# Sixty-four-wide attention probabilities and the mLSTM output: transposed by VectorE and the scratch instead of TensorE

## The chip, the cores and the metric

The kernel runs on one core of one Trainium2 chip, as one launch. The metric is the device time of a launch in microseconds (us); the median of several runs is compared. All times below are of this kernel on this chip.

## The reference

Two different blocks, each of two layers, on 256 tokens of width 1024, in fp32. The first block mixes retention, chunk attention and differential attention, and ends each layer in a feed-forward network. The change lies in the second block; of its layers this is the part that matters:

```python
u = rmsnorm(h, mix_norm)
z = u @ w_in                        # m_qk, m_v, m_o, m_i, m_f, a_q, a_k, a_v, g_m, g_a
m_qk = silu(causal_dwconv(m_qk, m_conv_w, m_conv_b))
hm = mlstm_chunkwise(mq, mk, mv, ig, lf)               # 4 heads of 256
hm = sigmoid(m_o) * head_rmsnorm(hm, m_out_norm)
aq = head_rmsnorm(a_q, a_q_norm)                        # 16 heads of 64
ak = head_rmsnorm(a_k, a_k_norm)                        # 4 heads of 64
ha = swa_gqa_sinks(aq, ak, av, a_sinks)                 # causal, window of 128
merged = sigmoid(g_m) * (hm @ w_branch_m) + sigmoid(g_a) * (ha @ w_branch_a)
h = h + merged @ w_out
```

and in `swa_gqa_sinks`, for each head and each block of 128 queries against the 256 keys of its own and the previous block:

```python
mx = maximum(max(scores), sink)
pr = exp(scores - mx)
attn = pr / (sum(pr) + exp(sink - mx))
out = attn @ v
```

Ahead of this mixing and behind it each layer has half a SwiGLU network of hidden width 2752, and at its end a gated projection of a second input.

## The kernel before, in words

**Weights and units.** All weights stream from HBM in 778 units of 128 rows by 1024 numbers. SP (SyncE) fetches a unit into `raw` (a ring of 13), ACT (ScalarE) rounds it to the high half `wh` (line 1372, a ring of 10), DVE (VectorE) subtracts to get the low half `wl` (line 1602), and PE (TensorE) multiplies: an fp32 product is three matmuls, high by high, high by low, low by high. Where the activations stand as the stationary operand's columns (features out by rows) a unit is 24 matmuls of 256 columns (lines 2100 to 2102); else 12 of 512 columns (lines 2113, 2117, 2118). These are called dense below.

**The order.** A planner in Python (`Plan`, `plan_block2`) writes one list of steps, and every engine walks that list and does its own part of each step, in that order. In the mixing stage the dense units are woven with side steps (attention, gates, norms, moves). `weave` takes the two lists and a string of digits, `UNITS_AMONG_2`: digit k says how many units follow side step k. There is no scheduler; what stands in the list is what each queue does.

**Attention of the second block.** Heads go in pairs, sixteen heads as eight pairs a layer. Queries are two blocks of 128 (row tiles 0 and 1). Tile 0 sees 128 keys, tile 1 sees 256, so a head has 384 probabilities per partition in `Pn` (four heads in turn). The steps of a pair:

- `aa_s`: PE makes the scores (lines 2234, 2237), DVE takes them out of PSUM with the mask and the row maximum (1989, 1991), ACT takes the exponential with its sum (1558).
- `even`: DVE adds the sink and makes the reciprocal (1742, 1744); ACT scales the probabilities (1384), four instructions.
- `probs_T`, per head: PE transposes three blocks of 128x128 by the identity (2160), ACT copies the bank to `PT` (1447).
- `aa_pv`: PE multiplies by the values (2249, 2251). `o_split` follows for every second pair: ACT and DVE make the halves `ha`.

**The state output.** The mLSTM heads end in `m_fin`, whose last rows are scaled on DVE (1978) into `mo`, two row tiles of 128x1024. Four steps `split` turn them by PE, four 128x128 blocks each (2160); ACT takes the high halves out of PSUM (1375), DVE the low halves (1668), into `hm`. The units of `branch_m` read `hm` and wait for the last of these steps (`t_m`).

**The scratch way.** Elsewhere the kernel already transposes without PE: DVE transposes 32x32 blocks of a tile into a staging tile (step `block`, lines 1607 and 1628), SP writes it to DRAM by four DMAs (`out`, line 1190, into `moved`), reads it back with the blocks permuted (`back`, line 1194), and then ACT copies it (`copy`), or ACT and DVE make its halves (`halve`: 1402 and 1640, for the retention output `rg`). A read of the returned tile goes in runs of 32 numbers. Keys `ak` and queries `aq0`, `aq1` of this stage go that way, through `mo` and `merged`, which are free at that time.

GpSimd (POOL) turns the first block's queries and keys (`rope`, lines 1333 to 1338) and spreads the mLSTM gates (`m_spread`). The causal convolution of `m_qk` and its silu run on DVE and ACT (1892, 1900), once per column block, behind the units of that block.

The lines of `weave` that set the order:

```python
take(int(table[0]))
for sd, n in zip(side, table[1:]):
    left.pop(0)
    self.steps.append(sd)
    take(int(n))
take(len(dense))
```

Of the kernel before, what the change touches and what calls it, by code (L numbers as in the profile page):

```python
# [15 lines left out]
P = 128  # L16
S = 256
# [24 lines left out]
UNITS_AMONG_1 = "0101110101110001100001010111012101001101011210111000111212311002101010201102243"  # L42
UNITS_AMONG_2 = "100110300011211002110001101011110011110401001111100100111101101000101020040102"
# [104 lines left out]
class Plan:  # L148
# [22 lines left out]
    def weave(self, before, dense, side, table):  # L171

        dense = list(dense)

        def take(n):
            while dense and (n > 0 or dense[0].kind != "unit"):
                st = dense.pop(0)
                if st.kind == "unit":
                    assert not any(sd.t is not None and sd.t == st.after_t for sd in left), st.u
                    assert not any(sd.kind == "o_split" and sd.o + 1 == st.after_o for sd in left), st.u  # L180
                    n -= 1
                self.steps.append(st)

        assert len(table) == len(side) + 1, (len(table), len(side))
        self.steps = before
        left = list(side)
        take(int(table[0]))
        for sd, n in zip(side, table[1:]):
            left.pop(0)
            self.steps.append(sd)  # L190
            take(int(n))
        take(len(dense))
# [46 lines left out]
    def moved(self, what, name, **kw):  # L239
# [10 lines left out]
        return kw.get("m") or kw.get("n")  # L250
# [112 lines left out]
def plan_block1(p, t_x):  # L363
# [111 lines left out]
    p.weave(before, dense_a + p.begin(), side, UNITS_AMONG_1)  # L475
# [158 lines left out]
def plan_block2(p, t_x):  # L634
# [3 lines left out]
    def split_rows(src, dst, nkt, rows=None):  # L638
        for r in range(R):
            for kg in range(0, nkt, 4):  # L640
                last = p.next_t()
                p.add("split", t=last, src=src, dst=dst, tile=r, kg=kg, scale=1.0, rows=rows, n=p.count("hi"))
        return last

# [28 lines left out]
    for i, (name, c0, dst, off) in enumerate([("akv", 5128, "aqk", 1024), ("aq0", 4104, "aqk", 0),  # L673
                                              ("aq1", 4616, "aqk", 512)]):
        kept_rows(name, c0, dst, off, (i + 1) % 2)
        if name == "akv":
            p.add("a_ksquare", kept=q["akv"])
        else:
            if name == "aq0":
                p.add("a_knorm")  # L680
                p.moved("block", "ak")
            p.moved("block", name, kept=q[name])
# [8 lines left out]
    p.moved("out", "aq1")  # L691
# [20 lines left out]
    p.add("load", name="gain_ffn2", n=p.cc["mgated"])  # L712
# [6 lines left out]
    g_a = [gate2("ha", 6664, j, None) for j in range(2)]  # L719
    dense_a = p.begin()  # L720
# [4 lines left out]
    for name in ("ak", "aq0", "aq1"):  # L725
        if name == "aq1":
            p.moved("back", name)
        c_a = p.moved("copy", name)
# [8 lines left out]
    q["o"] = heads(p, "aa", AH // 2, scores, q["akv"])  # L737
# [15 lines left out]
    p.add("load", name="gain_ple", t=tt[MH - 1])  # L753
    t_m = split_rows("mo", "hm", KT, rows=p.cc["rows"])
# [6 lines left out]
    p.weave(before, dense_a + p.begin(), side, UNITS_AMONG_2)  # L761
# [3 lines left out]
    for j in range(2):  # L765
        c = p.chunk(("w_branch_m", [(512 * j, 512 * j + 512)]), "hm", KT, 512, p.flip(), t_m)
# [152 lines left out]
MOVED = ('rg0', 'rg1', 'oc', 'rq', 'rk', 'dq', 'dk', 'ak', 'aq0', 'aq1')  # L919
# [4 lines left out]
def build(nc, plan, a):  # L924

    with ExitStack() as ctx:
# [199 lines left out]
        def of2(w, h):  # L1126
# [6 lines left out]
                 "dk": b["merged"][:, 1, :],  # L1133
                 "rg0": b["rv"][:, 0, :],
# [4 lines left out]
                 "aq1": b["merged"][:, 1, :]}  # L1139
# [21 lines left out]
        with nc.Block() as block:  # L1161
            @block.sync
            def _(sp):
# [8 lines left out]
                for st in steps:  # L1172
# [13 lines left out]
                    elif st.kind == "out":  # L1186
                        sp.wait_ge(blocked, st.n)
                        to = a["moved"][MOVED.index(st.name)].rearrange("(q j b n) -> b j q n", q=4, j=32, b=4)
                        for k in range(4):
                            sp.dma_start(to[k], stage[st.name][32 * k:32 * k + 32, :].rearrange("p (q n) -> p q n", q=4))\  # L1190
                              .then_inc(moved_out[st.name], 16)
# [1173 lines left out]
```

## Time and profile before

| what | value |
|---|---|
| median of 3 runs | 2295.64 us (2295.2 to 2296.63) |
| the profiled execution | 2293.15 us |
| its span (first to last instruction) | 2291.4 us |
| PE busy | 2278.3 us, 99%, 11144 instructions |
| DVE busy | 1533.0 us, 67% |
| ACT busy | 1232.8 us, 54% |
| POOL busy | 134.6 us, 6% |
| DMA moved | 483.08 MB, mean 211 GB/s |

The profiled execution is one of its own, and its time is not among the three. A busy share is an average over the whole span; the mixing stage of the first layer of the second block runs from about 1150 to 1390 us, that of the second layer some 700 us later. Matmuls are pipelined, so that the printed duration of one is longer than what it adds to PE's list; what a group adds is read from the starts of the instructions around it.

### The profile page before, as it was taken

The numbers are of one execution on the slowest core, as the hardware profiler recorded it, in microseconds if no ns is written. First come the engines' busy times: TensorE is split into PE (matmuls) and PEld (weight loads), VectorE is DVE, ScalarE is ACT, GpSimd is POOL, SyncE is SP. The second block draws the span as 40 slices with busy tenths as digits, with TensorE's granted clock in tenths as the row PEclk, the third lists the DMA queues.
The fourth block names the chain that finished last, engine by engine and source line by source line (L and its number), as shares of the span: only waits on it lengthen the run. The fifth ranks groups of instructions, "written<-read, shape, count | busy, mean of one in ns | idle before, by whom it ended". The sixth has DMA issues, their size and how long they took to land.

```text
span 2291.4 us, 30120 instructions
## 1 busy us (share of the span) xinstructions
PE 2278.3 (99%) x11144; PEld 1902.6 (83%) x11144; DVE 1533.0 (67%) x2411; ACT 1232.8 (54%) x1890; POOL 134.6 (6%) x141
## 2 busy tenths in 40 slices
PE   9999999999999999999999999999999999999999
PEld 8887888888888888888888888888888888888887
DVE  6667786566687866676487666664765687657654
ACT  6556444445555444355467754554544477645443
POOL 3140000013220000000000000000000000000000
PEclk9999999999999999999999999999999999999999
DMA  8556568756485587487564444875677564456772
GB/s 337 197 181 257 192 230 293 225 184 211 148 293 192 184 278 240 164 274 248 188 232 154 165 153 160 270 244 195 220 239 239 180 221 157 148 175 204 233 238 87
DMA packets 179857, 483.08 MB, mean 211 GB/s; under 512 B 20480, under 2 KB 65152, under 8 KB 178688
## 3 DMA queue, kind: packets, MB, share of 16 engines
q1 hardware_dynamic: 179712, 481.16, 62.8%
q8 instruction: 90, 1.47, 0.3%
q14 instruction: 55, 0.45, 0.1%
HBM read 452.24 MB, written 28.84 MB: 210 GB/s over the span
## 4 chain that ended last, share of the span: by engine, by line
PE 94%; DVE 3%; DMA 1%; ACT 1%; issue 1%; SPq 0%; DVEq 0%; ACTq 0%
PE bank L2113 28%; PE bank L2118 27%; PE bank L2117 27%; PE bank L2160 2%; PE bank L2100 2%; PE bank L2101 2%; PE bank L2102 2%; DMA raw<-in_weights 1%; DVE wl L1602 1%; PE bank L2249 1%; PE bank L2211 0%; PE bank L2182 0%; PE bank L2234 0%; ACT wh L1372 0%; SPq L1190 0%
## 5 line engine op out<-in xcount | busy, mean ns | idle before, releaser
L1372 ACT ACTIVATE wh<-raw 128x1024 fp32r<-128x1024 f32 (+1 forms) x778 | 813.6, 1051 | 774.7 <-PE bank L2118 684.1
L1602 DVE TENSOR_TENSOR wl<-raw,wh 128x1024 fp32r<-128x1024 f32 (+1 forms) x778 | 932.7, 1229 | 271.0 <-ACT wh L1372 267.8
L2113 PE MATMUL bank<-wh,xh 128*128 128x512 f32 (+1 forms) x2102 | 825.8, 393 | 5.3 <-issue 4.0
L2118 PE MATMUL bank<-wh,xl 128*128 128x512 f32 (+1 forms) x2102 | 815.9, 388 | 0.0
L2117 PE MATMUL bank<-wl,xh 128*128 128x512 f32 (+1 forms) x2102 | 814.9, 388 | 0.0
L2113 PEld LDWEIGHTS bank<-wh,xh 128*128 128x128 f32 x2102 | 394.7, 188 | 86.9 <-issue 7.8
L2118 PEld LDWEIGHTS bank<-wh,xl 128*128 128x128 f32 x2102 | 394.5, 188 | 81.1
L2117 PEld LDWEIGHTS bank<-wl,xh 128*128 128x128 f32 x2102 | 394.9, 188 | 77.1
L2113 PE MATMUL bank<-wh,act_h 128*128 128x512 f32 x528 | 205.9, 390 | 0.0
L2118 PE MATMUL bank<-wh,act_l 128*128 128x512 f32 x512 | 199.3, 389 | 0.0
L2117 PE MATMUL bank<-wl,act_h 128*128 128x512 f32 x512 | 199.3, 389 | 0.0
L2113 PEld LDWEIGHTS bank<-wh,act_h 128*128 128x128 f32 x528 | 99.1, 188 | 20.4
L2118 PEld LDWEIGHTS bank<-wh,act_l 128*128 128x128 f32 x512 | 96.1, 188 | 20.1
L2117 PEld LDWEIGHTS bank<-wl,act_h 128*128 128x128 f32 x512 | 96.1, 188 | 19.6
L2100 PE MATMUL bank<-xh,wh 128*128 128x256 f32 x384 | 110.6, 288 | 0.0
L2102 PE MATMUL bank<-xh,wl 128*128 128x256 f32 x384 | 108.6, 283 | 0.0
L2101 PE MATMUL bank<-xl,wh 128*128 128x256 f32 x384 | 108.6, 283 | 0.0
L2039 DVE SCALAR_TENSOR_TENSOR ffn_a<-bank,scr,ffn_s 128x256 f32<-128x256 f32 (+1 forms) x96 | 39.6, 457 | 72.3 <-ACT ffn_s L1568 72.2
L1405 ACT ACTIVATE act_h<-ffn_a 128x512 fp32r<-128x512 f32 x66 | 41.6, 630 | 70.8 <-DMA ffn_a<-turn 70.4
L2100 PEld LDWEIGHTS bank<-xh,wh 128*128 128x128 f32 x384 | 73.5, 191 | 1.4 <-issue 1.0
L2101 PEld LDWEIGHTS bank<-xl,wh 128*128 128x128 f32 x384 | 73.6, 192 | 0.1
L2102 PEld LDWEIGHTS bank<-xh,wl 128*128 128x128 f32 x384 | 73.5, 191 | 0.0
(347 smaller groups left out, 2068.5 us busy)
## 6 DMA issues: line engine op xcount, KB each, us to landing
raw<-in_weights SPq DMA_DIRECT2D x760, 512.0 KB, 4.3
turn<-ffn_s SPq DMA_DIRECT2D x264, 64.0 KB, 2.8
ffn_a<-turn SPq DMA_DIRECT2D x66, 256.0 KB, 4.6
raw<-in_weights SPq DMA_DIRECT2D x16, 384.0 KB, 3.4
ln<-in_ln SPq DMA_DIRECT2D x4, 1024.0 KB, 7.5
moved<-merged SPq DMA_DIRECT2D x32, 128.0 KB, 6.6
merged<-moved SPq DMA_DIRECT2D x8, 512.0 KB, 5.3
bias<-in_bias SPq DMA_DIRECT2D x2, 1024.0 KB, 8.6
```

Of the source, the lines that this page charges most:

```text
L1372: act.activation(wh[:, u % NH, 0:used(u)], raw[:, u % NR, 0:used(u)], ACT.Copy).then_inc(hi_done, 1)
L1405: act.activation(b["act_h"][:, 2 * st.i:2 * st.i + 2, :].rearrange("p k (r b n) -> p (k r) b n", r=R, b=4), act_in(st.i), ACT.Copy).then_i ...
L1602: dve.tensor_tensor(wl[:, u % NR, 0:used(u)], raw[:, u % NR, 0:used(u)], wh[:, u % NH, 0:used(u)].bitcast(F32), ALU.subtract).then_inc(lo_ ...
L2039: ins = dve.scalar_tensor_tensor(dst, up, root[:, r:r + 1], s_in, ALU.mult, ALU.mult)
L2100: pe.matmul(out, w_h, lh[:, kt, :], start=st.first and i == 0, stop=False)
L2101: pe.matmul(out, w_h, ll[:, kt, :], start=False, stop=False)
L2102: last = pe.matmul(out, w_l, lh[:, kt, :], start=False, stop=st.last and i == st.nk - 1)
L2113: pe.matmul(out, h, w_h, start=st.first and i == 0, stop=False)
L2117: pe.matmul(out, h, w_l, start=False, stop=False)
L2118: last = pe.matmul(out, lo, w_h, start=False, stop=ends)
L2160: last = pe.transpose(bank[:, i * P:(i + 1) * P], piece, ident[:, :])
L2249: pe.matmul(out, vs[:, 0, :], pt[:, 0:S], start=True, stop=False)
```

## The change

What it does, in the second block's mixing:

- **Probabilities.** `probs_T` goes for these heads. A pair's two times 384 numbers per partition are transposed together by DVE in 32x32 blocks (new branch of `block`, 128x768), written to the scratch and read back, and `aa_pv` multiplies from the returned staging tile, in runs of 32 numbers, behind the landing (`moved_back`). The eight pairs use three staging places in turn: two in `merged`, one in `PT`.
- **Scaling.** `even` keeps its reciprocal on DVE; the multiplication goes from ACT to POOL, two instructions a pair.
- **Steps apart.** The exponential is a step of its own, `aa_exp`. A table, `PAIRS_AT` and `PAIR_STEPS`, sets the order of a pair's seven steps against those of the other pairs.
- **State output.** The four `split` go; `mo0` and `mo1` take `block`, `out`, `back`, `halve`, staged in `mv`. `branch_m` waits for `halve`.
- **Moves.** `aq1` is transposed later, through `mo` (behind the copy of `ak`, which used it). The gate rows `m_rows` and `m_arow` stand behind all scores. `a_root` is a step of its own, `m_spread` stands later, and the loads of `gain_ffn2` and `gain_ple` moved. `weave` now takes for each side step the number of units ahead of it (`PLACES_2`). `PLACES_1` writes the first block's order in the new form; it moves nothing there.

```diff
-UNITS_AMONG_2 = "100110300011211002110001101011110011110401001111100100111101101000101020040102"
+PLACES_2 = (1, 1, 1, 2, 2, 3, 7, 8, 9, 15, 6, 14, 6, 7, 9, 9, 10, 10, 11, 12, 12, 13, 13, 13, 14, 15, 15, 16, 16, 16,
...
+PAIRS_AT = (6, 9, 12, 15, 19, 22, 25, 28)
+PAIR_STEPS = (("pv", 10), ("back", 7), ("exp", 1), ("even", 3), ("s", 0), ("block", 4), ("out", 5))
...
+        left = sorted(zip(places, side), key=lambda pair: pair[0])
+        done = 0
+        for st in dense:
+            if st.kind == "unit":
+                while left and left[0][0] <= done:
+                    self.steps.append(left.pop(0)[1])
...
-    q["o"] = heads(p, "aa", AH // 2, scores, q["akv"])
+    for _, _, what, pair in sorted((at + after, k, what, pair) for pair, at in enumerate(PAIRS_AT)
+                                   for k, (what, after) in enumerate(PAIR_STEPS)):
+        h = 2 * pair
+        if what == "s":
+            done[h], maxed[h] = scores(h)[1], p.cc["maxed"]
+        elif what == "exp":
+            p.add("aa_exp", h=h, mx=maxed[h])
+        elif what == "even":
+            evens[pair] = p.count("even", 2)
+            p.add("even", h=h, of="aa", soft=done[h], m=p.count("shares"))
+        elif what == "block":
+            p.moved("block", f"pair{pair}", h=h, m=evens[pair])
+        elif what in ("out", "back"):
+            p.moved(what, f"pair{pair}", h=h)
+        else:
...
+            p.add("aa_pv", h=h, o=q["o"], name=f"pair{pair}", kept=q["akv"])
...
-    t_m = split_rows("mo", "hm", KT, rows=p.cc["rows"])
+    for what in ("block", "out", "back", "halve"):
+        for r in range(R):
+            h_m = p.moved(what, f"mo{r}", rows=p.cc["rows"], dst="hm", tile=r)
...
-        c = p.chunk(("w_branch_m", [(512 * j, 512 * j + 512)]), "hm", KT, 512, p.flip(), t_m)
+        c = p.chunk(("w_branch_m", [(512 * j, 512 * j + 512)]), "hm", KT, 512, p.flip(), None, after_h=h_m)
...
+            stage[f"pair{i}"] = (flat[:, 0:768], flat[:, 768:1536], b["PT"][:, :, :].rearrange("p a n -> p (a n)"))[i % 3]
...
+                    elif st.kind == "even" and st.of == "aa":
+                        n = st.h
+                        pool.wait_ge(shares, st.m)
+                        for r in (1, 0):
+                            part = b["Pn"][:, n % 4:n % 4 + 2, 128:384] if r else b["Pn"][:, n % 4:n % 4 + 2, 0:128]
+                            last = pool.tensor_tensor(part, part, of2(rc, n)[:, 2 * r:2 * r + 2].unsqueeze(2)
+                                                      .broadcast_to([P, 2, 256 if r else P]), ALU.mult)
+                        last.then_inc(evened, 2)
...
+                    elif k == "block" and st.name.startswith("pair"):
+                        dve.wait_ge(evened, st.m)
+                        dve.transpose(stage[st.name].rearrange("p (q m n) -> p q m n", q=4, m=6),
+                                      b["Pn"][:, st.h % 4:st.h % 4 + 2, :].rearrange("p a n -> p (a n)")
+                                      .rearrange("p (m q n) -> p q m n", m=6, q=4)).then_inc(blocked, 1)
...
-                        turned(st.t)
+                        if k == "ca_pv":
+                            turned(st.t)
+                        else:
+                            pe.wait_ge(moved_back[st.name], 16 * (st.l + 1))
...
+                        if k == "aa_pv":
+                            pairs = landed[st.name].rearrange("p (b m n) -> p m b n", b=4, m=6)
+                            sides = [(out, pairs[:, 3 * i:3 * i + 3], vs) for i, (out, pt, vs) in enumerate(sides)]
```

The program's order of instructions shows the moves at three places. In it a row is a line of the source, an operation, output and inputs by their names, the shape, and how many stand in a row.

PE, first layer, before: a pair's scores (`akT`, `aqT`) and another pair's output product (`PT`, `av`) stand together between dense matmuls; the triples of transposes stand alone, as the first row behind a dense one.

```order
L2102 MATMUL bank<-xh,wl 128x256
L2234 MATMUL bank<-akT,aqT 128x256 x2
L2237 MATMUL bank<-akT,aqT 128x128 x2
L2249 MATMUL bank<-PT,av 64x256 x2
L2251 MATMUL bank<-PT,av 64x128 x2
L2113 MATMUL bank<-wh,xh 128x512
```

```order
L2101 MATMUL bank<-xl,wh 128x256
L2102 MATMUL bank<-xh,wl 128x256
L2160 MATMUL bank<-ident,Pn 128x128 x3
L2100 MATMUL bank<-xh,wh 128x256
L2101 MATMUL bank<-xl,wh 128x256
```

PE, the change: the product now reads `merged` (or `PT`) and stands ahead of the scores.

```order
L2135 MATMUL bank<-xh,wl 128x256
L2290 MATMUL bank<-merged,av 64x256 x2
L2292 MATMUL bank<-merged,av 64x128 x2
L2267 MATMUL bank<-akT,aqT 128x256 x2
L2270 MATMUL bank<-akT,aqT 128x128 x2
L2133 MATMUL bank<-xh,wh 128x256
```

```order
L2150 MATMUL bank<-wl,xh 128x512
L2151 MATMUL bank<-wh,xl 128x512
L2290 MATMUL bank<-merged,av 64x256 x2
L2292 MATMUL bank<-merged,av 64x128 x2
L2133 MATMUL bank<-xh,wh 128x256
```

No row of transposes is left there. Of the eight products of a layer the second, third and fourth stand with scores, as in the first of these pieces; the other five stand alone, as in the second, which is the first product.

DVE, one pair's cycle in the change: convolution's silu, reciprocal of one pair, its neighbour's scores out of PSUM (rows of `Pn,sc_119`; two more follow the same form), and the transpose of the first, 128x768.

```order
L1933 SCALAR_TENSOR_TENSOR mT<-gt,mT 128x512
L1775 TENSOR_TENSOR scr<-sc_119 128x4
L1777 RECIPROCAL scr<-scr 128x4
L2022 ISA Pn,sc_119<-bank,masks 128x256
L2022 ISA sc_119 128x1
L2024 ISA Pn,sc_119<-bank,masks 128x128
```

```order
L2035 TENSOR_TENSOR sc_119<-sc_119,vec_117 128x4
L1628 TENSOR_TENSOR wl<-raw,wh 128x1024
L1632 STREAM_TRANSPOSE merged<-Pn 128x768
L1628 TENSOR_TENSOR wl<-raw,wh 128x1024 x2
L1775 TENSOR_TENSOR scr<-sc_119 128x4
L1777 RECIPROCAL scr<-scr 128x4
```

Before, four low halves (`x4`) stood where now one, the transpose and two stand.

DVE at the state output, before:

```order
L1978 SCALAR_TENSOR_TENSOR mo<-m_o,scr,mo 128x256 x8
L1602 TENSOR_TENSOR wl<-raw,wh 128x1024 x4
L1668 TENSOR_TENSOR hm_l<-bank,hm_h 128x4x128 x2
L1602 TENSOR_TENSOR wl<-raw,wh 128x1024
L1668 TENSOR_TENSOR hm_l<-bank,hm_h 128x4x128 x2
```

and in the change:

```order
L2011 SCALAR_TENSOR_TENSOR mo<-m_o,scr,mo 128x256 x8
L1628 TENSOR_TENSOR wl<-raw,wh 128x1024
L1638 STREAM_TRANSPOSE mv<-mo 128x1024 x2
L1628 TENSOR_TENSOR wl<-raw,wh 128x1024
L2048 SCALAR_TENSOR_TENSOR merged<-gt,bank 128x512 x2
L1628 TENSOR_TENSOR wl<-raw,wh 128x1024 x6
L1673 TENSOR_TENSOR hm_l<-mv,hm_h 128x8x128 x2
```

The low halves of `hm` now stand behind two transposes and eight units' low halves, and read the returned `mv` instead of a PSUM bank.

## Rows read from the trace of the kernel before

**Rows 1.** The page, busy time, share of the span and instructions of each engine.

```profile
PE 2278.3 (99%) x11144; PEld 1902.6 (83%) x11144; DVE 1533.0 (67%) x2411; ACT 1232.8 (54%) x1890; POOL 134.6 (6%) x141
```

**Rows 2.** PE's waits: line, waited for, us in total, times, longest us.

```profile
PE bank L2182 <- ACT kT L1393: 1.1, 1, 1.1
```

**Rows 3.** One stretch: us, PE, PEld, DVE, ACT, POOL busy, clock, DMA share, GB/s.

```profile
1200.00:1225.00 25.00, 25.00 (x173) 22.21 (x172) 19.68 (x57) 17.80 (x42) 2.02 (x6) 1.00 0.45 154
```

**Rows 4.** Groups by line, PE's transposes: busy us, mean ns of one, idle before.

```profile
L2160 PE MATMUL bank<-ident,Pn 128*128 128x128 f32 x192 | 31.3, 275 | 0.0
...
L2160 PE MATMUL bank<-ident,mo 128*128 128x128 f32 x32 | 4.1, 272 | 0.0
```

**Rows 5.** Timeline of PE around three transposes: start us, us, instruction.

```profile
1210.67 0.29 PE L2102 MATMUL bank<-xh,wl 128*128 128x256 f32 x1
1210.79 0.49 PE L2160 MATMUL bank<-ident,Pn 128*128 128x128 f32 x3
...
1211.24 0.28 PE L2101 MATMUL bank<-xl,wh 128*128 128x256 f32 x1
```

**Rows 6.** Timeline of PE, into a pair's scores.

```profile
1217.08 0.28 PE L2102 MATMUL bank<-xh,wl 128*128 128x256 f32 x1
1217.29 0.70 PE L2234 MATMUL bank<-akT,aqT 64*128 64x256 f32 x4
```

**Rows 7.** Timeline of PE, out of the product that follows them.

```profile
1218.94 0.50 PE L2113 MATMUL bank<-wh,xh 128*128 128x512 f32 x1
1219.28 0.40 PE L2117 MATMUL bank<-wl,xh 128*128 128x512 f32 x1
1219.51 0.39 PE L2118 MATMUL bank<-wh,xl 128*128 128x512 f32 x1
```

**Rows 8.** Groups by line: the halves of the returned retention output.

```profile
L1640 DVE TENSOR_TENSOR oa_l<-rg,oa_h 128x1024 fp32r<-128x1024 f32 x4 | 4.9, 1222 | 1.1 <-ACT oa_h L1402 1.1
...
L1402 ACT ACTIVATE oa_h<-rg 128x1024 fp32r<-128x1024 f32 x4 | 4.2, 1062 | 0.9 <-DMA rg<-moved 0.9
```

**Rows 9.** Timeline of DVE: two transposes, then low halves while GpSimd works.

```profile
153.64 2.36 DVE L1607 STREAM_TRANSPOSE rv<-rg 128x1024 f32<-128x1024 f32 x2
155.93 7.92 DVE L1602 TENSOR_TENSOR wl<-raw,wh 128x1024 fp32r<-128x1024 f32 x5
```

**Rows 10.** Timeline of DVE, the stage: convolution, reciprocal, scores, a low half.

```profile
1219.55 2.93 DVE L1892 SCALAR_TENSOR_TENSOR mT<-bank,convw,mT 128x255 f32<-128x255 f32 x6
...
1222.99 0.16 DVE L1742 TENSOR_TENSOR scr<-sc 128x4 f32<-128x4 f32 x1
...
1223.28 0.39 DVE L1989 CUSTOM_DVE_ANT_0 Pn<-bank,masks 128x256 f32<-128x256 f32 x1
...
1225.03 1.22 DVE L1602 TENSOR_TENSOR wl<-raw,wh 128x1024 fp32r<-128x1024 f32 x1
```

**Rows 11.** Timeline of DVE: four low halves behind the last scaled rows of mo.

```profile
1359.88 4.62 DVE L1602 TENSOR_TENSOR wl<-raw,wh 128x1024 fp32r<-128x1024 f32 x4
```

**Rows 12.** Timeline of POOL: one multiplication alone, one beside DVE's low halves.

```profile
139.45 0.74 POOL L1338 TENSOR_TENSOR dq<-rs 128x256 f32<-128x256 f32 x1
...
159.36 1.72 POOL L1334 TENSOR_TENSOR rs<-dk,rope 128x256 f32<-128x256 f32 x1
```

**Rows 13.** Timeline of SP's queue: keys out, a weight unit, keys back.

```profile
1171.60 1.85 SPq L1190 DMA_DIRECT2D moved<-mo  x4
1173.49 0.44 SPq L1177 DMA_DIRECT2D raw<-in_weights  x1
...
1176.46 1.13 SPq L1194 DMA_DIRECT2D mo<-moved  x1
```

**Rows 14.** DMA issues: KB each, median us from issue to landing.

```profile
dk<-moved SPq DMA_DIRECT2D x2, 512.0 KB, 7.0
...
mo<-moved SPq DMA_DIRECT2D x2, 512.0 KB, 6.2
```

**Rows 15.** Timeline of PE: the first dense matmul behind the last mLSTM product.

```profile
1351.40 0.58 PE L2113 MATMUL bank<-wh,xh 128*128 128x512 f32 x1
```

More of the change, by code:

```diff
@@ L169, in begin, with weave @@
         return kept
[L171 to L184, printed above, removed]
-        self.steps = before
[L186 to L192, printed above, removed]
+    def weave(self, before, dense, side, places):
+        assert len(places) == len(side), (len(places), len(side))
+        self.steps = before
+        left = sorted(zip(places, side), key=lambda pair: pair[0])
[4 more added lines that the diff above has]
+                    self.steps.append(left.pop(0)[1])
+                assert not any(sd.t is not None and sd.t == st.after_t for _, sd in left), st.u
+                assert not any(sd.kind == "o_split" and sd.o + 1 == st.after_o for _, sd in left), st.u
+                done += 1
+            self.steps.append(st)
+        self.steps += [sd for _, sd in left]
     def flip(self):
@@ L249, in moved @@
         self.add(what, name=name, **kw)
-        return kw.get("m") or kw.get("n")
+        return kw["m"] if what == "halve" else kw.get("n")
     def turns(self, src, dst, nkt, tile, scale=1.0, rows=None, fed=0):
@@ L636, in plan_block2 @@
     fed = {}
[L638 to L643, printed above, removed]
     def ffn(name, which, t_x, after_in):
@@ L690, in plan_block2 @@
     p.moved("back", "aq0")
-    p.moved("out", "aq1")
     p.add("p_split")
@@ L719, in plan_block2 @@
     g_a = [gate2("ha", 6664, j, None) for j in range(2)]
+    p.add("load", name="gain_ffn2", n=p.cc["mgated"])
     dense_a = p.begin()
@@ L724, in plan_block2 @@
         p.add("a_sum", tile=r)
[L725 to L728, printed above, removed]
+    p.add("a_root")
+    for name in ("ak", "aq0"):
+        p.moved("copy", name)
+    for what in ("block", "out", "back", "copy"):
+        c_a = p.moved(what, "aq1", kept=q["aq1"], m=p.cc["copied"] - 1)
     p.add("m_log2")
@@ L752, in plan_block2 @@
     p.add("m_fin", rows=p.count("rows"), o=p.o - 1)
-    p.add("load", name="gain_ple", t=tt[MH - 1])
-    t_m = split_rows("mo", "hm", KT, rows=p.cc["rows"])
+    for what in ("block", "out", "back", "halve"):
+        for r in range(R):
+            h_m = p.moved(what, f"mo{r}", rows=p.cc["rows"], dst="hm", tile=r)
+        if what == "block":
+            p.add("load", name="gain_ple", t=tt[MH - 1])
     side = p.begin()
@@ L1377, in _ @@
                                        scale=st.scale).then_inc(t_hi, 1)
-                    elif k == "even" and st.of == "aa":
-                        act.wait_ge(shares, st.m)
-                        for i in range(2):
-                            for r in (1, 0):
-                                part = b["Pn"][:, (st.h + i) % 4, 0:256] if r else b["Pn"][:, (st.h + i) % 4, 256:384]
-                                at = 2 * (st.h % 8) + 2 * r + i
-                                last = act.activation(part, part, ACT.Copy, scale=rc[:, at:at + 1])
-                            last.then_inc(evened, 1)
                     elif k == "o_split":
@@ L1555, in _ @@
                             for r in (1, 0):
-                                part = b["Pn"][:, n % 4, 0:256] if r else b["Pn"][:, n % 4, 256:384]
+                                part = b["Pn"][:, n % 4, 128:384] if r else b["Pn"][:, n % 4, 0:128]
                                 at = 16 * r + n
```

61 lines of the change are left out of this document (39 added, 22 removed), and 3 rows, old and new, of the table PLACES_2.

## The prediction

> **What bounds the kernel now.** I read the page first: PE is busy for 2278.3 of 2291.4 us [rows 1]. A busy PE need not be one that never waits, so next the waits of PE: behind the program's start, the longest that another engine or a transfer causes is 1.1 us, once, where scores of the first block wait for keys that have gone through the scratch [rows 2]. So the time is the length of PE's own list. An edit earns what it takes out of that list and costs what it makes PE wait. In the stage concerned, the attention of the second block, VectorE is busy 19.7 of 25 us beside a full PE [rows 3]: near enough to full that it has to be counted too. The granted clock is 1.00 there, so no part of the sum comes from the clock.
>
> **What leaves PE.** By line, PE has 192 transposes of Pn and 32 of mo [rows 4]. Of the 192, by the program, 48 per layer are the sixteen heads' three blocks, 96 in both layers; the rest belongs to the first block and to the mLSTM heads and stays. What three of them cost is not the 275 ns of one, which overlap, but what they add between dense matmuls: from the first of three at 1210.79 to the second dense start behind them at 1211.24 is 0.45 us, where a dense step is 0.12 (1210.67 to 1210.79) [rows 5]. So 0.33 us a triple, 0.11 a transpose; 32 triples are 10.6 us, 32 transposes of mo 3.5. **14.1 us leave PE's list.**
>
> **What comes back.** Scores and output product stay, in other company. A group pays at its edges: 0.21 us from the last dense start to its first (1217.08 to 1217.29), where 0.12 is the step [rows 5, 6], and 0.34 behind it (1218.94 to 1219.28), where 0.23 is the step of 512 columns [rows 7]: 0.2 a group. Before, six of eight pairs a layer have scores and product back to back, 1.85 us together (1217.08 to 1219.28 is 2.20, less steps of 0.12 and 0.23) [rows 6, 7]; the change leaves three such and parts three. 6 x 0.2 = 1.2 us come back in both layers. The product also streams its probabilities out of the staging buffer in runs of 32 elements. No row shows a matmul that streams so. The nearest are ACT's and VectorE's reads of returned blocks in such runs, 1062 and 1222 ns for 128x1024 [rows 8], against 1.22 for VectorE's low half in one run [rows 10], so the lower end is nothing, and I take it. Upper end: the product at double, 0.8 more of the joint 1.85, times 16, 13 us. The Trainium skill ("SBUF — State Buffer", Door 1) says that consecutive reads within a 16-byte line run at full rate; by it runs of 128 bytes would be free, and no run here shows it. So 14.1 - 1.2 = **12.9 us at best, if PE never waits.**
>
> **What VectorE gets.** Per pair a transpose of 768 elements: two of 1024 take 2.36 us [rows 9], so 0.89. For mo it loses four evacuations and gains two transposes and two halves, where little else presses. In a pair's cycle of the change (three weight units) it has one convolution with its silu, one reciprocal and one evacuation of scores, 5.48 us back to back (1219.55 to 1225.03) [rows 10]; three low halves at 1.13 (four end to end are 4.62, the first of them 1.22) [rows 10, 11]; the transpose; and half a 512-column output split, 0.3 at the same pace. Together 10.1 us. PE takes for the cycle three units (24 steps of 0.12 or 12 of 0.23, 2.8 us each) and 1.85 to 2.05 of groups: 10.3 to 10.5. It fits, barely. ScalarE loses four scalings and two copies a pair; that work lay beside PE and is worth nothing by itself.
>
> **The scaling on GpSimd.** A 128x256 multiply takes 0.74 us there alone and 1.72 when VectorE's low halves run [rows 12], and five such halves then took 7.92 us [rows 9], where five alone would take 5.8 [rows 11]. A pair has three times 256 elements: 2.2 us alone, 5.0 at worst. VectorE meanwhile does the evacuation, 1.75 us out of PSUM, and one low half before it comes to the transpose, 2.9 us. I take 2.6, near the free end, because only the last third meets a low half; VectorE then waits for nothing and loses up to 0.4 us a pair. Here the Trainium skill speaks against the change: "SBUF — State Buffer", Who interferes with whom, has it that a VectorE instruction with two SBUF inputs and a GpSimd one that reads SBUF exclude each other for a whole instruction. The trace agrees (1.72 against 0.74). What it does if it hits every pair is the second rival.
>
> **The new waits of PE.** Each product waits until its probabilities are back from the scratch. Pair 0: its transpose stands behind the convolution of unit 412 and a silu. Convolutions start 2.35 us after their unit's last step (1217.08 + 0.12, then 1219.55) [rows 6, 10]; convolution and silu are 3.44 of the 5.48, the transpose 0.89: 6.7 us. Out and back of 512 KB took, for the keys, from 1171.60 to 1176.46 [rows 13] and then 6.2 [rows 14], 11.1 us; 384 KB at three quarters of the way back make 9.6 (estimate). The product stands six units and two score groups behind unit 412: 16.8 + 2.1 = 18.9 us. Chain 16.3 to 17.8, **slack 1.1 to 2.6 us.** Pair 5 stands the same way; the others have one to two us more. On SP each "out" waits for a transpose and each "back" for a landing, and weight loads queue behind them: late by 4 to 5 us at most, against thirteen units in the ring, so nothing.
>
> The state output: from the product's end at 1351.40 [rows 15] to the last scaled row at 1359.88 [rows 11] is 8.5 us; then a low half 1.1, a transpose 1.2, the first tile's "out" 1.9 and a weight load 0.4 on SP [rows 13], 11.1 for the second tile's way, 1.06 + 1.22 for its halves [rows 8]: 26.5 us. The branch that needs it starts ten units behind the product, 27.2 us. **Slack 0.7 us**, where before the transposes stood on PE with nothing to fetch. Rows 2 show such a slack missed by 1.1.
>
> I charge 1 us a layer for these nine narrow places. **Forecast: 12.9 - 2.0 = 10.9 us off.** The profiled execution took 2293.15 us, so 2282.3 by its own sum; the median of the runs, 2295.64, stands 2.5 above that execution, and a median is what is measured: 2284.7 us.
>
> **The rivals.**
> *Transfers land late.* For it: one kind of way back has a median of 7.0 us [rows 14], and the slack is 1 to 2. If each trip takes 2.5 us over my count, a product waits about 1 us; three pairs are under way at once, so one wait serves three, and 2.7 waits a layer with 2 us at the state output make 9 us in both layers: 12.9 - 9 = 3.9 off, 2291.7. Against it: the DMA share of the stage is 0.45 [rows 3].
> *VectorE becomes the bound, and the kernel slower.* Mechanism: GpSimd and the low halves keep stopping each other. A scaling then takes 5.0 us, VectorE stands 2.1 at each transpose, and its low halves cost 0.45 more each: 10.1 + 2.1 + 1.35 = 13.5 us a cycle against 10.4 of PE. It decides from 11.4 on, where eight pairs' lateness, less the slack, eats the 6.5 us of a layer. At 13.5 it is 8 x 3.1 - 1.5 = 23 us a layer, 46 - 13 = 33 slower: 2329. For it: rows 9 and 12. Against it: the evacuation reads PSUM, and GpSimd's longer instruction fits beside it.
> *The strided stream costs PE.* At double price 13 us, all of the gain: 2295.6, or 2298 with the waits.
>
> **How the numbers follow.** Forecast 0.60, late transfers 0.20, VectorE bound 0.13, strided stream 0.07. Less than 0.2% (4.6 us) a measurement of this kernel cannot tell from no change. The forecast and over half of the late transfers (0.12) lie beyond it: faster 0.72. The rest of those and half of the strided stream: same 0.12. VectorE bound and the other half: slower 0.16. The range goes from no wait at all, 2282.7 with 0.7 for the scatter of runs, 2282, to late transfers with under 2 us left, 2294; it leaves out VectorE bound and the dear strided stream.
>
> **What the profile of the changed kernel would show.** Right: 128 transposes fewer on PE; its waits for returned blocks under 4 us in all; a joint group still at 1.85 us; VectorE at 22 to 24 of 25 us in the stage; scalings of 2 to 3 us a pair. Wrong: waits of 1 us and more at most products, with the landing as releaser (late transfers), or behind a transpose that waited for GpSimd (VectorE bound), or a joint group well above 1.85 with no wait (strided stream).

## The result, and the profile after

The change took **2277.78 us** (median of 4 runs, 2277.49 to 2279.07) beside 2295.42 us of before (4 runs, 2294.44 to 2296.63): a ratio of 0.9923, 95% interval 0.9911 to 0.9935, or 17.6 us less. Forecast were 10.9 us less with a range down to 2282.0. Faster was right; the size was not, and the time lies below the range.

The profiled execution took 2279.07 us over a span of 2277.4. It is the slowest of the four runs, as that of before was faster than all of its own: the two profiled executions stand 14.1 us apart where the medians stand 17.6.

The page of the change, busy time, beside [rows 1]:

```profile
PE 2265.8 (99%) x11016; PEld 1890.6 (83%) x11016; DVE 1553.8 (68%) x2427; ACT 1200.1 (53%) x1790; POOL 166.6 (7%) x173
```

PE has 128 instructions fewer, exactly the transposes removed. The waits of PE in the change (line, waited for, us in total, times, longest):

```profile
PE bank L2215 <- ACT kT L1419: 2.4, 2, 1.8
...
PE bank L2146 <- issue: 1.3, 4, 0.6
```

Two things are to be seen. No product of the second block waits for a returned block. And "issue", time for which the view names nothing that PE waited for, fell from two waits of 2.0 us to four with 0.6 as the longest. Here is the same view of before, its first row, which the prediction passed over:

```profile
PE bank L2113 <- issue: 4.0, 2, 2.0
```

The stage, in the window of [rows 3] (us, PE, PEld, DVE, ACT, POOL busy, clock, DMA share, GB/s):

```profile
1200.00:1225.00 25.00, 25.00 (x164) 22.42 (x163) 24.11 (x65) 15.47 (x33) 3.63 (x5) 1.00 0.73 227
```

VectorE is now busy 24.1 of 25 us, ScalarE less than before, PE still full, the granted clock unchanged at 1.00. The DMA share went from 0.45 to 0.73.

A product with another pair's scores, in the timeline of PE, beside [rows 6, 7]:

```profile
1238.91 0.28 PE L2135 MATMUL bank<-xh,wl 128*128 128x256 f32 x1
1239.12 0.65 PE L2290 MATMUL bank<-merged,av 128*64 128x256 f32 x4
...
1241.00 0.28 PE L2134 MATMUL bank<-xl,wh 128*128 128x256 f32 x1
```

From 1238.91 to 1241.00 is 2.09 us, less two steps of 0.12 is 1.85: what the group took before. Streaming the probabilities in runs of 32 numbers cost PE nothing.

The scaling on GpSimd and the transposes on VectorE, by line (busy us, mean ns | idle before):

```profile
L1374 POOL TENSOR_TENSOR Pn<-Pn,scr 128x512 f32<-128x512 f32 x16 | 20.2, 1264 | 242.0 <-DVE scr L1777 242.0
L1374 POOL TENSOR_TENSOR Pn<-Pn,scr 128x256 f32<-128x256 f32 x16 | 10.7, 670 | 0.0
```

```profile
L1632 DVE STREAM_TRANSPOSE merged<-Pn 128x768 f32<-128x768 f32 x12 | 11.6, 970 | 0.0
```

1.9 us a pair, and VectorE stood idle 0.0 us ahead of its transposes.

**Where the time went.** Over each layer's mixing stage, what stands between dense matmuls (scores, products, transposes, gates) takes 39.45 us of PE's list before and 33.00 after, summed from the starts: 6.45 a layer, **12.9 in both**. That is the sum of the prediction to the tenth, and it holds term by term: a triple of transposes stands at 0.33 to 0.34 us, a pair's scores alone at 1.04, its product alone at 1.00, both together at 1.85. The stage as a whole, from the first of its units behind the opening feed-forward network to the first unit of the branch that reads the state output, is 224.69 and 224.75 us before and 216.71 and 217.11 after: 15.6 us less. So 2.7 us came from beyond the list. They are in PE's waits. Outside the two stages nothing was gained: between them PE takes 437.8 us before and 437.6 after, behind them 252.1 and 252.2. In before, at the unit behind the second convolution block (PE, with idle and releaser in brackets):

```profile
1189.66 0.28 PE L2102 MATMUL bank<-xh,wl 128*128 128x256 f32 x1
1191.91 0.47 PE L2113 MATMUL bank<-wh,xh 128*128 128x512 f32 x1 [1.97 <-issue]
```

and on VectorE ahead of it (the root of the norms, from its first instruction to its last, the convolution, and what follows):

```profile
1184.83 0.18 DVE L1583 TENSOR_SCALAR scr<-sc 128x32 f32<-128x32 f32 x1
...
1187.51 0.18 DVE L1594 TENSOR_SCALAR sc<-scr 128x32 f32<-128x32 f32 x1
1187.73 1.23 DVE L1602 TENSOR_TENSOR wl<-raw,wh 128x1024 fp32r<-128x1024 f32 x1
1188.87 2.94 DVE L1892 SCALAR_TENSOR_TENSOR mT<-bank,convw,mT 128x255 f32<-128x255 f32 x6
1191.72 1.22 DVE L1602 TENSOR_TENSOR wl<-raw,wh 128x1024 fp32r<-128x1024 f32 x1
```

The unit at 1191.91 writes the PSUM bank that the first convolution reads; it starts as the convolution's last instruction ends. The convolution came late because the root's thirteen instructions stood ahead of it on VectorE. In the change:

```profile
1191.21 0.28 PE L2135 MATMUL bank<-xh,wl 128*128 128x256 f32 x1
1191.72 0.47 PE L2146 MATMUL bank<-wh,xh 128*128 128x512 f32 x1 [0.23 <-issue]
```

```profile
1188.68 2.94 DVE L1925 SCALAR_TENSOR_TENSOR mT<-bank,convw,mT 128x255 f32<-128x255 f32 x6 [1.69 <-PE bank L2135]
1191.53 0.17 DVE L1609 TENSOR_SCALAR scr<-sc 128x32 f32<-128x32 f32 x1
```

Start to start and less a step, PE lost 2.13 us there before in the first layer and 2.21 in the second; now it loses 0.39 and 0.40. One wait is new, ahead of the branch, where the halves of the state output come last:

```profile
1365.43 0.39 PE L2151 MATMUL bank<-wh,xl 128*128 128x512 f32 x1
1366.05 0.47 PE L2146 MATMUL bank<-wh,hm_h 128*128 128x512 f32 x1 [0.23 <-issue]
```

0.39 us in the first layer and 0.77 in the second.

### The profile page after: what moved, and what is told of

It is laid out like the page before. It is cut to its first block, busy times and chain, and to the rows that moved or that the text cites. A ratio compares the mean times of both kernels' runs of the same rounds, so it can differ in the third digit from the quotient of the medians.

```text
span 2277.4 us, 29888 instructions
## 1 busy us (share of the span) xinstructions
PE 2265.8 (99%) x11016; PEld 1890.6 (83%) x11016; DVE 1553.8 (68%) x2427; ACT 1200.1 (53%) x1790; POOL 166.6 (7%) x173
## 4 chain that ended last, share of the span: by engine, by line
PE 96%; DMA 2%; DVE 1%; SPq 1%; ACT 1%; issue 0%; POOL 0%; DVEq 0%; ACTq 0%
PE bank L2146 28%; PE bank L2151 28%; PE bank L2150 27%; PE bank L2133 2%; PE bank L2134 2%; PE bank L2135 2%; PE bank L2193 2%; DMA raw<-in_weights 1%; SPq L1215 1%; PE bank L2290 1%; PE bank L2244 0%; PE bank L2215 0%; PE bank L2267 0%; DVE wl L1628 0%; ACT wh L1406 0%
## 5 line engine op out<-in xcount | busy, mean ns | idle before, releaser
L1333 POOL TENSOR_TENSOR scr<-scr 128x1 f32<-128x1 f32 x12 | 10.2, 852 | 976.6 <-DVE scr L1860 638.2
```

## The experiments

The theory to test: the sum of the list holds, the products never wait, and the surplus comes from `a_root`, the root as a step of its own. Rivals: the surplus comes from the products and scalings themselves; or it is scatter between executions.

**1. The root alone, in the kernel before.**

```diff
-UNITS_AMONG_2 = "100110300011211002110001101011110011110401001111100100111101101000101020040102"
+UNITS_AMONG_2 = "1001010300011211002110001101011110011110401001111100100111101101000101020040102"
...
+    p.add("a_root")
...
-                        if r == R - 1:
+                    elif k == "a_root":
```

> The kernel before with one part of the change alone: the root of the norms (13 small VectorE instructions) is a step behind the first convolution instead of ahead of it. Theory of the root: in the profile of before PE stands 2.13 us in each layer ahead of the unit behind the second convolution block, because the first convolution starts only when the root is done (1188.87 us) and holds its PSUM bank until 1191.7. With the root behind it, ScalarE's part of the convolution (done at 1187.4) sets the start, 2.9 us of convolution end at 1190.4, and PE stands 0.6: 1.5 us a layer, 3.0 us faster than before, about 2292.4 us. Rival, the surplus of the change comes from its products and scalings: no change against before. Rival, the surplus is scatter between executions: no change either.

Measured: 2295.93 us (11 runs) beside 2294.5 (15 runs), ratio 1.0005, interval 0.9996 to 1.0014. **The theory as stated fell**: no gain. The trace shows why. The wait at the convolution did go, from 2.13 to 0.40 us, but two others came, at the first transposes of the probabilities and at the unit behind them:

```profile
PE bank L2161 <- ACT Pn L1385: 2.8, 2, 1.4
PE bank L2101 <- ACT mv L1411: 1.7, 2, 0.9
```

```profile
1224.62 0.39 PE L2119 MATMUL bank<-wh,xl 128*128 128x512 f32 x1
1226.42 0.52 PE L2161 MATMUL bank<-ident,Pn 128*128 128x128 f32 x3 [1.41 <-ACT Pn L1385]
```

Each is in both layers. PE won 1.7 us a layer and gave back 2.8: the stage is 225.73 and 225.71 us long, 1.0 longer than in before. Where the 2.8 come from is seen on VectorE. It had the root to do at that time and now stands idle 1.2 us ahead of the convolution; the root comes behind it, and the first scores leave PSUM later. In before the scores are first read here:

```profile
1199.79 0.42 DVE L1989 CUSTOM_DVE_ANT_0 Pn<-bank,masks 128x256 f32<-128x256 f32 x1
```

and in this run:

```profile
1188.02 2.94 DVE L1893 SCALAR_TENSOR_TENSOR mT<-bank,convw,mT 128x255 f32<-128x255 f32 x6 [1.21 <-PE bank L2103]
...
1201.85 0.42 DVE L1990 CUSTOM_DVE_ANT_0 Pn<-bank,masks 128x256 f32<-128x256 f32 x1
```

Counted from the starts of the stages (1147.79 and 1148.68) the scores are read 1.2 us later, while PE arrives 1.7 us sooner; what hangs on them (exponential, reciprocal, scaling on ScalarE) then comes 2.9 us late by this sum, where 2.8 are lost. So the wait at the convolution was one face of VectorE's pace in this stretch, and without it the same pace shows at the next place. The median hides the 2.0 us that the stages lost: ten of the eleven runs have a mean granted clock of 1.000, and they take 2296.0 us on average, where the five of before on that chip with the same clock take 2293.6 (see 7).

**2. The root put back, in the change.**

```diff
-    p.add("a_root")
...
-                    elif k == "a_root":
+                        if r == R - 1:
```

> The change with the root of the norms put back ahead of the first convolution. Theory of the root: PE stands 2.1 us there again in each layer where the change shows 0.4, so 3.5 us slower than the change, about 2281.3 us, and the wait shows at the same unit. Rivals (surplus from the products and scalings, or scatter): the time of the change, 2277.8.

Measured: 2284.57 us (5 runs, 2279.65 to 2288.68), ratio to before 0.9951 (0.9937 to 0.9966). The wait is back at its place, at 1.65 us instead of 0.39:

```profile
1195.02 0.28 PE L2134 MATMUL bank<-xh,wl 128*128 128x256 f32 x1
1196.79 0.47 PE L2145 MATMUL bank<-wh,xh 128*128 128x512 f32 x1 [1.49 <-issue]
```

So of the 1.74 us a layer that this wait lost, the root's place makes 1.26, 2.5 us in both. The rest, 0.5 a layer, is not traced; the two transposes of `aq1` no longer stand ahead of it on VectorE either, but that was not tried apart. The median stands further off than 2.5 us; its runs spread over 9 us, and its profile has 5 us more ahead of the stage, in work that the edit leaves alone. Twice in that profile, behind waits of 2.3 and 1.8 us that both lie ahead of a stage, the granted clock stood at 0.50 for 3.4 us (from 192.7 and from 1810.6). The two runs with a mean clock of 1.000 took 2279.65 and 2281.18, on average 2.4 us more than the change's runs at that clock (see 7).

Taken together, 1 and 2 correct the theory: **the parted root gains nothing by itself, and is worth 2.5 us once PE no longer transposes behind the scores.**

**3. The state output by PE again, in the change.**

```diff
-    for what in ("block", "out", "back", "halve"):
-        for r in range(R):
-            h_m = p.moved(what, f"mo{r}", rows=p.cc["rows"], dst="hm", tile=r)
+    for r in range(R):
+        t_m = p.turns("mo", "hm", KT, r, rows=(p.cc["rows"], p.cc["rows"]))
```

> The change with the state output turned by PE again (four steps of eight transposes' halves as before, no scratch). By the sum: 32 transposes come back, 3.5 us, and the waits ahead of the branch (0.4 us a layer in the profile of the change) go: 2.7 us slower than the change, 2280.5. Rival: the way through the scratch costs something the waits do not show (SP's queue, VectorE's two transposes), then less than 2, down to no difference.

Measured: 2281.67 us (5 runs), ratio to before 0.9941 (0.9929 to 0.9953); 3.6 us above the change, whose 14 runs of this study have a median of 2278.12. The trace has the 32 transposes again and no wait ahead of the branch. That is near the 2.7 expected and above the rival's 2; with a scatter of 1.8 us a run it does not measure the way through the scratch more closely.

**4. The scaling on ScalarE, in the change.** Four instructions a pair, as before; GpSimd's two go.

```diff
-                        pool.wait_ge(shares, st.m)
...
+                        act.wait_ge(shares, st.m)
...
+                                last = act.activation(part, part, ACT.Copy, scale=rc[:, at:at + 1])
```

> The change with the scaling of the probabilities back on ScalarE (four instructions a pair) instead of GpSimd (two). Theory: ScalarE is busy 15 to 20 of 25 us there, the scaling takes it about 2 us as it takes GpSimd 1.6 to 2.9, and the products have 1.7 to 5.9 us between landing and use: the time of the change within 1 us, no waits of PE at the products. Rival, GpSimd is what makes the change fit: the scaling queues behind ScalarE's high halves, the landings come later by 2 us and more and the products with 1.7 to 3 us of slack wait: 1 us at several products, 3 to 8 us slower.

Measured: 2279.58 us (5 runs), ratio to before 0.9932 (0.9918 to 0.9946). That is within 1.5 us of the change's 2278.12, and no product waits. GpSimd is not what makes the change fit.

**5. The scaling on VectorE.** The same two multiplications, on VectorE behind the reciprocal.

```diff
-                            dve.reciprocal(r3, r3).then_inc(shares, 1)
+                            link(dve.reciprocal(r3, r3))
...
+                                last = dve.tensor_tensor(part, part, of2(rc, n)[:, 2 * r:2 * r + 2].unsqueeze(2)
```

> The change with the scaling on VectorE itself, two instructions a pair behind the reciprocal, 1.1 us (0.69 and 0.42 as the first block's scaling takes it), and GpSimd out of it. VectorE is busy 22.8 to 23.8 of 25 us there, and its low halves stand 18 to 25 us ahead of PE. Theory: the lead takes up 8.8 us a layer, and the chain of a pair gets shorter by the 1.6 us of GpSimd less 1.1: within 1.5 us of the change. Rival, VectorE is the bound: it is over 25 of 25, the transposes come ever later, and from the fourth pair on the products wait: 3 to 8 us slower a layer, 6 to 16 in all.

Measured: 2284.99 us (5 runs) beside 2279.51 of the change on the same chip: 5.5 us slower, of which the stage shows 4.0 in the profile. The 1.5 that was expected was wrong, and so was the place of the rival: no product waits. PE stands at the unit behind a convolution again:

```profile
1269.74 0.39 PE L2267 MATMUL bank<-akT,aqT 64*128 64x128 f32 x4
1271.96 0.47 PE L2143 MATMUL bank<-wh,xh 128*128 128x512 f32 x1 [1.83 <-issue]
```

```profile
1268.93 2.94 DVE L1922 SCALAR_TENSOR_TENSOR mT<-bank,convw,mT 128x255 f32<-128x255 f32 x6
1271.78 0.68 DVE L1930 SCALAR_TENSOR_TENSOR mT<-gt,mT 128x512 f32<-128x512 f32 x1
```

The lead that VectorE's low halves have over PE does not help: what it has to bring in time here is the bank.

**6. Each product two units earlier.** The places of the eight `aa_pv` and their `o_split` less two.

```diff
-PLACES_2 = (1, 1, 1, 2, 2, 3, 7, 8, 9, 15, 6, 14, 6, 7, 9, 9, 10, 10, 11, 12, 12, 13, 13, 13, 14, 15, 15, 16, 16, 16,
+PLACES_2 = (1, 1, 1, 2, 2, 3, 7, 8, 9, 15, 6, 14, 6, 7, 9, 9, 10, 10, 11, 12, 12, 13, 13, 13, 14, 15, 15, 14, 16, 16,
-            16, 17, 18, 19, 19, 19, 19, 19, 20, 20, 22, 22, 22, 22, 23, 23, 24, 25, 25, 25, 25, 26, 26, 26, 27, 28,
+            16, 17, 18, 17, 17, 19, 19, 19, 20, 20, 20, 22, 22, 22, 23, 23, 24, 23, 23, 25, 25, 26, 26, 26, 27, 28,
-            28, 29, 29, 29, 29, 30, 31, 32, 32, 32, 32, 33, 35, 35, 38, 38, 32, 36, 37, 38, 39, 39, 40, 41, 41, 42,
+            28, 27, 29, 29, 29, 30, 31, 30, 30, 32, 32, 33, 33, 35, 36, 36, 32, 36, 37, 38, 39, 39, 40, 41, 41, 42,
```

> The change with each output product two weight units (5 to 5.8 us) earlier against everything else. In the profile of the change the returned probabilities land 1.7 to 5.9 us ahead of their product. Theory: landings decide then, all products but the third come 1.8 to 3.4 us too early; a wait also delays later scores, so that the lateness is met again: about 7 us a layer, and 0.6 a layer for three groups parted: 12 to 18 us slower than the change, with the waits at the products. Rival, the chain has more give than the landings show (VectorE and the queues catch up while PE waits): one wait of 2 to 3.4 us a layer serves all, 5 to 8 us slower.

Measured: 2315.21 us (4 runs) beside 2279.51: 35.7 us slower, twice the upper end of the theory. The waits of PE:

```profile
PE bank L2290 <- DMA merged<-moved: 21.9, 12, 4.0
PE bank L2290 <- DMA PT<-moved: 4.2, 4, 1.8
```

All sixteen products wait, 26.1 us. Where the change puts them, none does: the slack is real, and it ends within two units. The longest wait cost more than itself, as the granted clock fell in it. The stretch around it (columns as above; the clock is the last figure but two):

```profile
1220.00:1225.00 5.00, 0.99 (x7) 0.37 (x7) 4.79 (x17) 2.52 (x10) 4.51 (x8) 0.85 0.72 263
1225.00:1230.00 5.00, 5.00 (x18) 3.62 (x15) 2.47 (x4) 0.76 (x1) 1.62 (x3) 0.50 0.34 80
```

**7. The change twice more, beside before.**

> The change itself, unaltered, beside the kernel before on this chip. Theory: in the profiles the mixing stage of the two layers is 7.6 and 8.0 us shorter, and the rest of the program is the same work, so the medians differ by 15.6 us and what is over or under that (17.6 in the first comparison, 14.1 between the two profiled executions) is scatter in the first block's stretch. Rival: the change saves in stretches outside its stage too, then 17 to 18 again.

Measured: 2279.51 beside 2293.91 us, ratio 0.9937 (0.9925 to 0.9949): 14.4 us.

> The change once more beside before. Theory: 15.6 us faster as by the stage's length, between the 17.6 and 14.4 of the two comparisons; the ratio 0.9932. Rival (the change saves elsewhere too): 17 and more.

Measured: 2276.58 beside 2295.33 us, ratio 0.9926 (0.9913 to 0.9938): 18.8 us. The three comparisons give 17.6, 14.4 and 18.8. Over all, 14 runs of the change and 43 of before, the medians stand 17.0 apart, and runs of one kernel spread by some 1.8 us (standard deviation). In three profiles of the change the stage is the same within 0.6 us, while all that stands ahead of it, the first block and the opening feed-forward network, takes 1138.6 to 1142.5, where it takes 1139.7 in that of before. So 15.6 us are shown, in the stage.

The 1 to 2 us above go with PE's granted clock, of which the record has the mean over the span for the 14 runs of the change and 39 of before:

| mean granted clock | before, runs and mean us | change, runs and mean us |
|---|---|---|
| 1.000 | 13, 2293.5 | 11, 2278.0 |
| 0.999 | 20, 2295.1 | 3, 2280.1 |
| 0.998 | 6, 2297.5 | none |

At 1.000 the two kernels stand 15.4 us apart, which is the stage's 15.6 within the scatter. The rest of the difference is that before ran more often with a clock that had fallen somewhere. The profile of 10 shows one such fall right behind the wait that the change shortens (last section). Over all kernels, those whose profile has a wait of PE of 1.6 to 4.0 us in the stage (before, 2, 5, 6 and 10) have 21 of 64 runs at 1.000, and the others (the change, 1, 3, 4, 8 and 9) 39 of 44. So the falls go with such waits; where each of them lay in the runs without a profile is not shown.

**8. Two more moves in the change.** The gates' logarithm behind the first convolution; the transposes of the state output ahead of one low half.

```diff
-PLACES_2 = (1, 1, 1, 2, 2, 3, 7, 8, 9, 15, 6, 14, 6, 7, 9, 9, 10, 10, 11, 12, 12, 13, 13, 13, 14, 15, 15, 16, 16, 16,
+PLACES_2 = (2, 1, 1, 2, 2, 3, 7, 8, 9, 15, 6, 14, 6, 7, 9, 9, 10, 10, 11, 12, 12, 13, 13, 13, 14, 15, 15, 16, 16, 16,
...
-            42, 42, 42, 43, 43, 44, 44, 46, 46, 47, 47, 47, 48, 49, 50, 51, 54, 54)
+            42, 42, 42, 43, 43, 44, 44, 46, 46, 46, 46, 47, 48, 49, 50, 51, 54, 54)
```

> The change with two more moves. The gates' logarithm (ScalarE's two tables of 1.28 us each) goes behind the first convolution instead of ahead of it: ScalarE's part of that convolution then comes 2.9 us earlier and the rest of PE's wait there (0.39 us a layer) goes. The transposes of the state output go ahead of one low half on VectorE: 1.1 us earlier, and the wait ahead of the branch (0.39 and 0.77 us) goes. By these 2.0 us faster than the change. Rival: the waits only move on, as a chain of VectorE and ScalarE sets the pace behind them: no difference, or slower.

Measured: **2275.99 us** (5 runs) beside 2279.51 of the change on the same chip, 3.5 less where 2.0 were expected; ratio to before 0.992 (0.9906 to 0.9933). In the profile the stage is 215.85 and 215.82 us, 2.1 less in all than the first profile of the change, and both waits are gone; PE passes the place of the stall in step:

```profile
1189.71 0.28 PE L2135 MATMUL bank<-xh,wl 128*128 128x256 f32 x1
1189.83 0.40 PE L2146 MATMUL bank<-wh,xh 128*128 128x512 f32 x1
```

**9. One move in the first block.** The first scores of the differential attention one unit later, on top of 8.

```diff
-            37, 39, 42, 43, 44, 44, 44, 46, 47, 47, 48, 48, 49, 49, 51, 51, 52, 53, 53, 55, 57, 61)
+            37, 40, 42, 43, 44, 44, 44, 46, 47, 47, 48, 48, 49, 49, 51, 51, 52, 53, 53, 55, 57, 61)
```

> The kernel of the two moves, and one more in the first block, which the change leaves alone: the first scores of its differential attention go one weight unit later. In the profiles so far PE stands 1.1 to 3.8 us a run there, behind ScalarE's copy of keys that come back from the scratch. Theory: that wait goes, in both layers, 2.2 us in the profile of the two moves, so 2.2 us faster than it, 5 to 6 faster than the change; the executions also scatter less. Rival: the chain behind these scores (mixing, transposes, product) is the late one, and the wait goes there: no difference.

Measured: 2275.45 us (4 runs) beside 2276.58 of the change on that chip; ratio to before 0.9917 (0.9903 to 0.993). The wait for the keys is gone from the list, and half a microsecond of waiting at that block's transposes has come. The 5 to 6 us were not there, and 8 and 9 were not run on one chip: no difference shown.

**10. The same move alone, in before.**

```diff
-UNITS_AMONG_1 = "0101110101110001100001010111012101001101011210111000111212311002101010201102243"
+UNITS_AMONG_1 = "0101110101110001100001010111012101001101011210111000111213211002101010201102243"
```

> The kernel before with that one move of the first block alone. Theory: faster than before by its 1.1 us of wait in the profile and up to 2 or 3 in other executions, and a smaller spread than the 4 to 6 us that executions of before have shown on one chip. Rival: same time and spread as before; then the spread between comparisons is from elsewhere.

Measured: 2293.74 us (11 runs, 2291.45 to 2296.55) beside 2295.33 (15 runs, 2291.29 to 2297.7), ratio 0.9994 (0.9985 to 1.0003): not to be told from before, with the same spread. The scatter is not from that wait; here too it goes with the clock (2292.9 us on average in the five runs at 1.000, 2294.6 in the six at 0.999).

## Why the prediction was right and wrong

- **The list of PE** (14.1 leave, 1.2 come back, 12.9): right. The stage's groups show 12.9. The price of 0.11 us a transpose, read from neighbouring starts at one triple, held for the sum of 128. The text ahead of the prediction calls five products of a layer alone; three are, and two stand with the gates' matmuls, which leaves the sum as it was.
- **The strided stream** taken at nothing: right, 1.85 us as in [rows 6, 7]. The upper end of 13 us fell. The rule of the Trainium skill ("SBUF — State Buffer", Door 1) agrees with that.
- **VectorE** at 22 to 24 of 25 us: right, 22.8 to 24.1. Experiment 5 shows how narrow it is: 1.1 us a pair more, and PE waits.
- **The scaling** at 2.6 us: measured 1.9. The rival that GpSimd and the low halves stop each other did not come, because the two seldom met. In the first layer six of eight pairs took 1.61 or 1.62 us, while VectorE read scores out of PSUM; one took 2.51 and one 2.95, and in both the first multiplication met a low half of VectorE that was already running, and took 1.93 us where it takes 1.04 else. The rule of the Trainium skill that spoke against the change ("SBUF — State Buffer", Who interferes with whom) is seen in those two. Two readings of the prediction were off here without changing the forecast: three times 1.72 is 5.2 us, not 5.0, and the 0.74 us that [rows 12] calls alone is an addition beside which a low half ran (that half took 1.81 us where one alone takes 1.13); GpSimd's neighbour at 137.81, with VectorE idle, took 0.74 as well.
- **Late transfers**: did not come. For pair 0 the way back was issued at 1221.02 and landed at 1225.73, the product stands at 1229.49: 3.8 us where 1.1 to 2.6 were forecast. Pairs land 1.7 to 5.9 us early.
- **The state output**, slack 0.7 us: missed by 0.39 and 0.77.
- **Where it failed: "I charge 1 us a layer for these nine narrow places."** Eight cost nothing and the ninth 1.2 us in both layers, so 0.8 too much. But the larger error is that the step counted only waits that the change adds. It took as given that before had none to lose: "behind the program's start, the longest that another engine or a transfer causes is 1.1 us". The first row of that same answer, two waits of 2.0 us put down to "issue", was not at the program's start; it was in this stage, once a layer. It was never placed on the timeline, and so `a_root`, which moves thirteen VectorE instructions behind the convolution, got no price. What PE lost there fell from 4.34 us to 0.79 in both layers, 3.5 us.
- The sum as it should have been: 12.9, plus 3.5, less 1.2, and 0.3 of small gaps: 15.5, where the stage shows 15.6. Against the forecast of 10.9 that is 4.7 more; the other 2 us to the first measurement are within what executions differ by and go with the granted clock (experiment 7).
- **The range** ended at "no wait at all", 2282: it held no case in which the change removes a wait.

## What to carry to other kernels

Before pricing a change, place every row of the bound engine's list of waits on the timeline, those without a named releaser too, and ask of each moved step whether it stands ahead of one. A wait on the bound engine can be one face of another engine's pace: taking it away alone gave nothing here, as VectorE was no sooner with what PE needed next, and it paid once the transposes that were late next had gone as well. Work moved off the full engine into a round trip pays in full as long as its users stand behind the landing with a slack of a few microseconds, read from the list of steps; beyond that each wait is paid at every round. And read each run's granted clock beside its time: at the same clock the two kernels stand 15.4 us apart, as the stage does, where the three medians gave 14.4 to 18.8.

## What was not expected of the hardware

After PE had stood idle 4.0 us (experiment 6, at 1224.47) its granted clock was 0.50 for the next 5 us, the lower of its two levels of 1.2 and 2.4 GHz, and a step of 512 columns took 0.42 us instead of 0.23:

```profile
1226.55 0.63 PE L2150 MATMUL bank<-wl,xh 128*128 128x512 f32 x1
1226.97 0.63 PE L2151 MATMUL bank<-wh,xl 128*128 128x512 f32 x1
```

In experiment 3 a wait of 1.9 us just ahead of the stage was enough; the stretch behind it had 0.57:

```profile
1149.00:1153.00 4.00, 3.96 (x15) 3.19 (x14) 2.79 (x5) 1.20 (x2) 0.00 (x0) 0.57 0.00 0
```

while the waits of 2.0 us in the stage of before left it at 1.00. In experiment 10, whose second block is that of before, the same wait in the second layer was followed by such a fall, and in the first layer it was not; that stage took 226.24 us where the first took 224.64. The unit behind the wait, and the stretch behind it:

```profile
1855.98 0.70 PE L2113 MATMUL bank<-wh,xh 128*128 128x512 f32 x1 [1.97 <-issue]
```

```profile
1856.00:1859.40 3.40, 3.40 (x8) 2.71 (x9) 3.33 (x5) 2.13 (x3) 0.00 (x0) 0.51 0.39 159
```

So a wait's length alone did not tell: the same wait of the same program did it in one place and not in the others. Where the clock falls, the work behind the wait is dearer too, here by 1.6 us. So the wait of 2.1 us on PE cost 2.1 us in one layer and 3.7 in another. And a profile can name a wait for a PSUM bank "issue": three times here (before, experiments 2 and 5) it ended within 0.2 us of the end of VectorE's reading of the bank.
